# Attention and output projection of each layer in one explicit order of steps

### What is the reference?

```python
# D = 1024, S = 256 latent rows, C = 256 context rows, 2 layers, 16 experts, top 2
for l in range(DEPTH):
    last = l == DEPTH - 1
    mod = (silu_c @ w_ada[l] + b_ada[l]).reshape(B, 6, D)      # modc the same from c_ctx
    h = modulate(rmsnorm(x, g_mix[l]), mod[:, 0, None], mod[:, 1, None])
    qa, ka, va, qb, kb, vb, uc = jnp.split(h @ w_in[l], SPLIT_POINTS, axis=-1)
    # context rows the same; rotary positions on latent qa, ka, qb, kb
    p = softmax(qa k^T / 8) for each of 4 heads and 2 maps     # keys: context and latent
    o_a = diff_head_norm((p[:, :, 0] - lam * p[:, :, 1]) @ v)  # rmsnorm per head of 128
    o_b = window_sink_gqa_latent(qb, kb, vb, kb_c, vb_c, attn_sink[l])
    o_c = conv_module(uc, ...)
    x = x + mod[:, 2, None] * (jnp.concatenate([o_a, o_b, o_c], axis=-1) @ w_out[l])
    if not last:
        xc = xc + modc[2] * (...)                              # context rows: same blocks
    tokens = modulate(rmsnorm(x, g_ffn[l]), mod[:, 3, None], mod[:, 4, None])  # + context rows if not last
    s = sigmoid(tokens @ router_w)                             # best group of 4, top 2 in it
    y = sum over chosen e of combine[:, e] * ((silu(t @ w1[e]) * (t @ w3[e])) @ w2[e])
    x = x + mod[:, 5, None] * y                                # and xc, if not last
return rmsnorm(x, g_final)
```

### Which lines change?

The rule that built the order is replaced by a written list of steps for each layer. The list holds the steps of TensorE (S, T, O, A, W, C, F, B, M, and now the turned rows U and the logits L) and those of VectorE and ScalarE (N maxima, Q head squares, H head norm, D gated residual add, R squares of the rows, G the expert input rows, Z scaled logits), and each engine takes its own steps from it. T and O now name units. `OUT_ORDER` begins with the convolution blocks 6 and 7, and the wait for M stands before block 0. The last tile's second half accumulates in bank 0 and its first in bank 7, and turned rows and logits have fixed banks. Each half, and not each tile, signals its residual add, so a tile's rows can be turned half by half.

```diff
                 for m in range(2):
                     put(("S", l, step[1], m), bank=2 * (step[1] % 2) + m)
             elif step[0] == "T":
-                put(("T", l, step[1]), (4, 5))
+                for x in jobs_of(l, step[1]):
+                    put(("T", l, x), (4, 5))
             elif step[0] == "O":
-                put(("O", l, step[1]), bank=6)
+                put(("O", l, jobs_of(l, step[1])[-1]), bank=6)
             elif step[0] == "A":
-                if step[2] == 0:
-                    put(("ada", 1, step[1]), bank=7)
+                if step[1] == 0:
+                    put(("ada", 1, 0 if l == 0 else 2), bank=7)
             elif step[0] == "W":
                 if step[3] == 0:
-                    put(("wo", l) + step[1:3], bank=7)
+                    put(("wo", l) + step[1:3], bank=0 if step[1:3] == (nq - 1, 1) else 7)
             elif step[0] == "C":
                 put(("modc", 1), (4, 5))
             elif step[0] == "F":
                 put(("modf", 1, 2), (4, 5))
             elif step[0] == "B":
                 put(("lb", 1), (4, 5))
-            else:
+            elif step[0] == "M":
                 put(("MA", l, step[1]), (4, 5))
-        for step in route_steps(l):
-            if step[0] == "W":
-                put(("wo", l) + step[1:])
-            elif step[0] == "T":
-                for h in range(2):
-                    put(("h2T", l, step[1], h))
-            else:
-                put(("rt", l, step[1]))
+            elif step[0] == "U":
+                put(("h2T", l) + step[1:], bank=1 + step[2])
+            elif step[0] == "L":
+                put(("rt", l, step[1]), bank=3 + step[1])
         put(("rk", l), bank=0)
...
-OUT_ORDER = (0, 1, 2, 3, 6, 7, 4, 5)
+OUT_ORDER = (6, 7, 0, 1, 2, 3, 4, 5)
...
+STEPS = (
+    ("S0 S1 A0 A1 A2 S2 A3 T0 N2 A4 S3 T1 N3 O0 S4 T2 N4 O1 S5 T3 N5 O2 A5 O3 A6 S6 S7 T4 A7 T5 N6 DA Q0 O4 N7 C W0.0.0 W0.0.1 "
+     "H0 O5 S8 M0 S9 T6 W0.0.2 T7 W0.0.3 N8 N9 O6 W0.0.4 W0.0.5 W0.0.6 T8 O7 S10 W0.0.7 T9 N10 D0.0 O8 S11 W0.1.0 W0.1.1 N11 "
+     "W0.1.2 O9 W0.1.3 S12 W0.1.4 T10 W0.1.5 T11 N12 Q1 O10 S13 W0.1.6 W0.1.7 T12 N13 S14 D0.1 O11 N14 W1.0.0 H1 W1.0.1 O12 "
+     "S15 M1 S16 T13 W1.0.2 T14 N15 O13 W1.0.3 W1.0.4 W1.0.5 S17 N16 T15 W1.0.6 N17 O14 W1.0.7 D1.0 O15 S18 S19 W1.1.0 W1.1.1 "
+     "T16 W1.1.2 T17 N18 Q2 O16 W1.1.3 W1.1.4 N19 O17 W1.1.5 S20 W1.1.6 T18 H2 S21 W1.1.7 M2 N20 T19 D1.1 N21 O18 S22 W2.0.0 "
+     "W2.0.1 W2.0.2 W2.0.3 T20 O19 N22 W2.0.4 S23 W2.0.5 W2.0.6 T21 W2.0.7 N23 O20 D2.0 R0 W3.1.0 O21 W3.1.1 W2.1.0 W2.1.1 "
+     "W2.1.2 Q3 W2.1.3 H3 W2.1.4 W2.1.5 M3 W2.1.6 T22 W2.1.7 R1 W3.1.2 T23 W3.1.3 W3.1.4 U0.0 D2.1 G0 O22 W3.0.0 W3.1.5 U0.1 "
+     "O23 U1.0 G1 R2 W3.0.1 L0 W3.0.2 W3.0.3 W3.0.4 W3.1.6 W3.0.5 W3.0.6 W3.0.7 Z0 U1.1 W3.1.7 G2 U2.0 D3.0 U2.1 L1 D3.1 R3 "
+     "U3.0 U3.1 L2 Z1 L3 G3 Z2 Z3 "),
+    ("S0 S1 A0 A1 A2 A3 S2 T0 S3 A4 N2 A5 T1 N3 O0 S4 A6 T2 N4 O1 A7 S5 T3 DA O2 N5 W0.0.0 O3 S6 W0.0.1 T4 S7 Q0 N6 H0 F O4 M0 "
+     "S8 W0.0.2 W0.0.3 T5 W0.0.4 T6 N7 N8 O5 W0.0.5 W0.0.6 S9 T7 N9 O6 W0.0.7 D0.0 O7 S10 S11 T8 W0.1.0 T9 N10 O8 B W0.1.1 "
+     "W0.1.2 N11 O9 W1.1.0 W0.1.3 W0.1.4 W0.1.5 T10 W0.1.6 W0.1.7 W1.1.1 Q1 T11 D0.1 H1 O10 M1 W1.0.0 W1.0.1 O11 W1.0.2 W1.1.2 "
+     "W1.1.3 W1.1.4 W1.1.5 W1.0.3 R0 W1.0.4 W1.0.5 W1.0.6 W1.0.7 W1.1.6 W1.1.7 G0 D1.0 U0.0 U0.1 D1.1 R1 U1.0 G1 U1.1 L0 Z0 L1 "
+     "Z1 "),
+)
+
+
 def attention_steps(l):
 
...
+    steps = []
+    for name in STEPS[l].split():
+        what, at_ = name[0], name[1:]
+        steps.append((what, at_) if at_ in ("A", "") else (what,) + tuple(int(a) for a in at_.split(".")))
+    return steps
+
+
+def jobs_of(l, n):
+
+    return [x for x, (a, _) in enumerate(t_jobs(l)) if a == n]
...
                 def second(i):
-                    act.wait_ge(x_add[l], i + 1)
+                    act.wait_ge(x_add[l], OUT_N * (i + 1))
+                    if i == 0:
+                        wait_made(act, ("S", l, len(units) - 1, 1))
+                    if l and i == 1:
+                        wait_made(act, ("O", l, len(tj) - 1))
                     s.activation(SQ2_OF[l][i], X[:, i], ACT.Square, accum_out=ss[:, i:i + 1]).then_inc(ss2[l], 1)
-
-                for st_ in attention_steps(l):
-                    if st_[0] == "T":
-                        copy_aT(st_[1])
-                        n, m = tj[st_[1]]
-                        if n + 2 < len(units) and m == (0 if units[n][1] < BLK_A else 1):
-                            exps(n + 2)
-                    elif st_[0] == "M":
-                        mixed(st_[1])
-                for i in range(nq - 2):
-                    second(i)
-
 
                 def store_h2(i):
                     act.wait_ge(h2_done[l], i + 1)
                     act.dma_start(h2D[l].rearrange("(t p) d -> t p d", p=P)[i], H2_OF[l][:, i]).then_inc(h2_out[l], 16)
 
-                def columns(i):
-                    if i >= 2:
+                def column_half(i, h):
+                    if h == 0 and i >= 2:
                         wait_made(act, ("rt", l, i - 2))
-                    for h in range(2):
-                        key = ("h2T", l, i, h)
-                        wait_made(act, key)
-                        taken(s.activation(hTr[:, i % 2, 4 * h:4 * h + 4], bank(key).rearrange("p (b t) -> p b t", b=4), ACT.Identity), key)
-
-                second(nq - 2)
-                for st_ in route_steps(l):
-                    if st_ == ("T", max(nq - 2, 1)):
-                        second(nq - 1)
+                    key = ("h2T", l, i, h)
+                    wait_made(act, key)
+                    taken(s.activation(hTr[:, i % 2, 4 * h:4 * h + 4], bank(key).rearrange("p (b t) -> p b t", b=4), ACT.Identity), key)
+
+                for st_ in attention_steps(l):
                     if st_[0] == "T":
-                        columns(st_[1])
-                        if st_[1] < nq - 1:
-                            store_h2(st_[1])
+                        for x_ in jobs_of(l, st_[1]):
+                            copy_aT(x_)
+                        if st_[1] + 2 < len(units):
+                            exps(st_[1] + 2)
+                    elif st_[0] == "M":
+                        mixed(st_[1])
+                    elif st_[0] == "R":
+                        second(st_[1])
+                    elif st_[0] == "U":
+                        column_half(st_[1], st_[2])
+                for i in range(nq - 1):
+                    store_h2(i)
...
-                    if u == BLK_A - 1:
-
-                        dve.drain()
-                        v.tensor_tensor(G[:, l], O[i % 2][:, 0:512], O[i % 2][:, 0:512], ALU.mult)
-                        dve.drain()
-                        v.tensor_reduce(ss4[:, i % 2], G[:, l].rearrange("p (h d) -> p h d", h=4), AX.X, ALU.add).then_inc(o_ss[l], 1)
+
+                def head_squares(i):
+                    dve.drain()
+                    v.tensor_tensor(G[:, l], O[i % 2][:, 0:512], O[i % 2][:, 0:512], ALU.mult)
+                    dve.drain()
+                    v.tensor_reduce(ss4[:, i % 2], G[:, l].rearrange("p (h d) -> p h d", h=4), AX.X, ALU.add).then_inc(o_ss[l], 1)
 
                 def head_norm(i):
                     dve.wait_ge(o_rs[l], i + 1)
@@ -1699,29 +1672,35 @@
                     v.tensor_tensor(bank(key), bank(key), mix_gate(l, cnd)[:, cols], ALU.mult)
                     dve.drain()
                     taken(v.tensor_tensor(X[:, i, cols], X[:, i, cols], bank(key), ALU.add), key)
-                    if h == OUT_N - 1:
-                        dve.drain().then_inc(x_add[l], 1)
-
-                def take_dense(step):
-                    if step[0] == "A":
-                        mod_rows((1, step[1]))
-                    else:
-                        add_half(step[1], step[2])
+                    dve.drain().then_inc(x_add[l], 1)
+
+                def make_h2(i):
+                    cnd = i // 2
+                    dve.wait_ge(rs2[l], i + 1)
+                    dve.wait_ge(bc_in[l][cnd], 32)
+                    v.scalar_tensor_tensor(H2_OF[l][:, i], X[:, i], rstd[:, i:i + 1], ffn_rows(l, cnd)[:, 1], ALU.mult, ALU.mult)
+                    dve.drain()
+                    v.tensor_tensor(H2_OF[l][:, i], H2_OF[l][:, i], ffn_rows(l, cnd)[:, 0], ALU.add).then_inc(h2_done[l], 1)
+
+                def scaled_logits(i):
+                    key = ("rt", l, i)
+                    dve.wait_ge(rs2[l], i + 1)
+                    wait_made(dve, key)
+                    taken(v.scalar_tensor_tensor(e_b[:, i], bank(key)[:, 0:E_N], rstd[:, i:i + 1], LB[:, i // 2], ALU.mult, ALU.add), key)
 
                 maxima(0)
                 maxima(1)
-                ended = None
                 for st_ in attention_steps(l):
-                    if st_[0] == "T" and tj[st_[1]][1] == 0:
-                        n = tj[st_[1]][0]
-                        probs(n)
-                        if n + 2 < len(units):
```

(173 more changed lines are left out.)

### Where does the old version spend its time?

The page is one execution under the profiler, slowest core; times in us unless marked ns, Lnnn a source line. Parts: engine busy times, 40 slices in busy tenths (PEclk is TensorE's granted clock), DMA queues, the critical chain, the costliest instruction groups (busy, mean ns, idle before and its releaser), DMA issues.

```text
span 1090.2 us, 24103 instructions
## 1 busy us (share of the span) xinstructions
PE 933.9 (86%) x9092; PEld 544.0 (50%) x9092; DVE 484.4 (44%) x1195; ACT 246.0 (23%) x485; POOL 181.5 (17%) x305
## 2 busy tenths in 40 slices
PE   4999999979998599989878699999888588956796
PEld 3536445555445366756444376543554344533453
DVE  1288436466554544534333557416742522211223
ACT  2100112343332122322222130122521121211121
POOL 1110000100010144434433310001100111110011
PEclk9999999999998799999999899999998699989898
DMA  9997612780127589999999997317832699999993
GB/s 377 416 381 298 251 57 78 217 352 1 40 92 277 196 350 408 419 415 413 413 412 399 411 337 284 138 45 250 357 117 101 213 414 410 404 413 417 409 422 152
DMA packets 55694, 314.95 MB, mean 289 GB/s; under 512 B 6892, under 2 KB 11828, under 8 KB 35120
## 3 DMA queue, kind: packets, MB, share of 16 engines
q1 hardware_dynamic: 46896, 293.68, 67.8%
q0 software_dynamic: 6800, 13.52, 3.5%
q10 hardware_dynamic: 1904, 6.37, 1.5%
HBM read 307.64 MB, written 11.60 MB: 293 GB/s over the span
## 4 chain that ended last, share of the span: by engine, by line
PE 53%; DMA 33%; DVE 6%; issue 3%; DVEq 2%; ACT 1%; SPq 0%; POOL 0%; PEld 0%; POOLq 0%; ACTq 0%; PEldq 0%
PE ps L2069 49%; DMA ring<-in_w 18%; DMA area<-in_w 6%; DMA cst<-in_w 3%; DMA HT<-in_w 2%; DMA ring<-in_w_in 2%; PE ps L2352 2%; DMA ring<-in_ada 1%; DMA XG<-in_w 1%; PE ps L2173 1%; PE ps L2196 1%; PE ps L2377 0%; DMA expert_rows<-area 0%; ACT area L1255 0%; DVE area L1665 0%
## 5 line engine op out<-in xcount | busy, mean ns | idle before, releaser
L2069 PE MATMUL ps<-ring,HT 128*128 128x512 f32 (+1 forms) x576 | 253.0, 591 | 4.2 <-DMA ring<-in_w_in 2.2
L2069 PE MATMUL ps<-ring,area 128*32 128x256 f32 x3520 | 216.4, 399 | 43.4 <-issue 29.9
L2069 PE MATMUL ps<-area 128*32 128x256 f32 (+6 forms) x2072 | 182.6, 401 | 17.6 <-DVE area L1898 10.1
L2069 PEld LDWEIGHTS ps<-ring,area 128*32 128x32 f32 x3520 | 125.6, 115 | 129.5 <-issue 62.7
L2069 PEld LDWEIGHTS ps<-ring,HT 128*128 128x128 f32 x576 | 108.1, 193 | 127.1 <-issue 121.6
L2069 PEld LDWEIGHTS ps<-area 128*32 128x32 f32 (+4 forms) x2072 | 111.0, 149 | 64.2 <-issue 36.8
L1941 DVE STREAM_TRANSPOSE area<-area 128x256 f32<-128x256 f32 x63 | 28.1, 446 | 169.0 <-PE ps L2069 168.1
L1036 POOL DMA_INDIRECT area<-h_rows,area x66 | 70.5, 1069 | 102.2 <-POOL area L1034 35.5
L2069 PE MATMUL ps<-HT,ring 128*128 128x256 f32 (+1 forms) x320 | 85.8, 424 | 1.1 <-DVE HT L1469 0.7
L1506 DVE SCALAR_TENSOR_TENSOR area<-area,CW 128x512 f32<-128x512 f32 (+1 forms) x120 | 68.8, 614 | 4.0
L2069 PEld LDWEIGHTS ps<-HT,ring 128*128 128x128 f32 x320 | 59.6, 190 | 20.4 <-issue 12.6
(11 more groups left out here) (243 smaller groups left out, 881.6 us busy)
## 6 DMA issues: line engine op xcount, KB each, us to landing
ring<-in_w SPq DMA_DIRECT2D x56, 2048.0 KB, 10.8
ring<-in_w_ada SPq DMA_DIRECT2D x20, 2048.0 KB, 22.1
area<-in_w SPq DMA_DIRECT2D x20, 1024.0 KB
ring<-in_w_in SPq DMA_DIRECT2D x9, 2048.0 KB, 17.7
HT<-in_w SPq DMA_DIRECT2D x16, 1024.0 KB
area<-in_w SPq DMA_DIRECT2D x8, 2048.0 KB, 10.6
late<-in_w SPq DMA_DIRECT2D x8, 1536.0 KB
ring<-in_ada SPq DMA_DIRECT2D x4, 2048.0 KB, 19.1
```

What stands on the lines that cost most here:

```text
L2069: return t_.matmul(out, lhsT, rhs, start=first, stop=last_)
```

### How fast was the old version?

| | before |
|---|---|
| time, median of 3 (us) | 1096.37 |
| profiled execution (us) | 1092.03 |
| its span (us) | 1090.2 |
| mean granted TensorE clock | 0.944 |
| PE busy | 933.9 us, 86% |
| DVE busy | 484.4 us, 44% |
| ACT busy | 246.0 us, 23% |
| POOL busy | 181.5 us, 17% |
| DMA in the chain that ended last | 33% |
| HBM traffic | 293 GB/s over the span |

### Did it help?

Change in run time: -3.1%.

The changed kernel took 1058.61 us (median of 4 runs, 1056.98 to 1059.49) where the kernel before took 1093.95 us: a ratio of 0.9687 with a 95% interval of 0.966 to 0.9714. It is 35 us faster.

The account below looks back on a forecast made before the run. The prediction took TensorE to bound the kernel where the change acts. From 1096.4 us it took 7 and 6 us of idle time and 3 us of clock, added 2.5 us of new waits: about 1083 us, range 1073 to 1095.

Parts of the forecast that it names:

- TensorE bounds these stages: From last projections to last routed row, TensorE is busy 119.15 of 133 us in layer 0, 72.94 of 86 in layer 1.
- TensorE waits for VectorE's probabilities: Idle time of 13.9 and 13.1 us is on the path: waits for probabilities, head squares and, at the end, turned rows.
- half of TensorE's idle time would be taken back: In both layers' stages the new order fills half the idle time: 7 us in layer 0, 6 us in layer 1.
- the first softmax of each layer has nothing to hide behind: At each layer's first softmax, waiting stays because no other work can cover it; no size of its own given.
- the clock would give 3 us back: At layer 1's end, 820 to 852 us, clock 0.82 loses about 5.8 of 32 us; fewer gaps return 3 us.
- new waits would cost 2 to 3 us: The fixed in-order queues bring new waits that lose two or three us, entered in the sum as 2.5.
- The three terms together: Forecast's idle time (7 and 6 us gained), clock (3 us gained) and new waits (2.5 us lost).
- the shift is carried to the end: Behind each stage the expert weights stream starts from buffers the projections free, with gaps (DMA share 0.46), so gains carry through.
- layer 1's last projection in line and the end of each layer would matter: Layer 1 ends with the last tile in line: 9.53 and 10.59 us of matmuls, gated add, turning, 2.78 us of logits.

### Why was the prediction wrong?

It had the direction and most of the mechanism and missed the size: it forecast 1083 us, no lower than 1073, and the kernel took 1058.61. It counted on a gain of 13 us, and 35 us came.

- That TensorE bounds these stages and that no matmul is added or removed: right. Its matmuls are 9092 in both kernels, and the attention and projection stages shrank from 150.63 to 135.28 us and from 103.06 to 85.05 us.
- That TensorE waits for VectorE's probabilities, for the head squares (L1689) and for ScalarE's copy of turned rows: right but for a name. L1689 is the head norm. The squares are L1682 and L1684, and they cost by standing ahead of a unit's probabilities, 1.5 us of the longest wait (3.6 us) in layer 1.
- That half of TensorE's idle time would be taken back, 7 us in layer 0 and 6 us in layer 1: this is the step that failed first. The idle time fell from 15.45 to 3.10 us and from 14.20 to 2.81 us, 23.7 us against 13. The reason given for what should stay, that the first softmax of each layer has nothing to hide behind, did not hold in layer 0: from 198 to 216 us, around it, the longest wait listed is 1.3 us in both kernels. The idle time was 17 waits of at most 2.2 us in layer 0 and 11 of at most 3.6 us in layer 1, on VectorE and ScalarE for the most part, and the projections had enough independent matmuls to cover nearly all of them.
- That the clock would give 3 us back: mis-sized. TensorE's busy time for the same matmuls fell by 3.0 us in layer 0 and by 6.6 us in layer 1, 9.6 us in all. In layer 1 that is clock: 0.91 of 103.06 us and 0.97 of 85.05 us make an estimate of 6.7 us less lost. In layer 0 the granted clock reads 0.98 in both kernels, which leaves room for 1.7 us at most, and where the rest of the 3.0 us comes from is not shown. The forecast counted only the 32 us at layer 1's end and took back half of what was lost there. It also held idle time and clock apart. With TensorE's order left as it was in the new code and only VectorE's squares, norm and one add moved, the kernel took 1083.87 us against 1093.97 us before, and in layer 1 the stage lost 8.5 us of busy time and only 2.2 us of idle time.
- That new waits would cost 2 to 3 us: they did not come. The waits listed after the change add up to 1.6 us in layer 0 and 2.8 us in layer 1.
- The three terms together, 10.7 us of idle time, 6.6 us of busy time and 2.5 us of waits that did not come, are 19.8 of the 22 us by which the gain exceeded the forecast.
- That the shift is carried to the end because the expert weights stream starts from buffers that these projections free: the carrying is right, 397.96 and 397.04 us lie between the two stages. The reason was not tested by a run of its own.
- That layer 1's last projection in line and the end of each layer would matter: right, but it is the smaller part. With the last tile's projection, the turned rows and the logits put back behind the attention in the old order, the kernel took 1066.88 us, so the end brings 8 of the 35 us.

**The main cause** of the gain is the order of steps between the attention units, on TensorE and VectorE together. It keeps TensorE fed through each chain of maxima, exponentials, probabilities, squares and norm, and in layer 1 also at a higher clock (0.97 against 0.91): with that order in the new code, the end left as it was, the kernel is 27 us faster (1066.88 against 1094.28 us, ratio 0.9764, 0.9713 to 0.9815). The new code without the new order gains nothing: with the old list in it the kernel took 1101.59 us. And in layer 0 it is a joint order. With only VectorE's maxima, head squares and head norm put back by the old rule the kernel took 1083.99 us, and with the gated adds put back as well 1093.44 us, no faster than the kernel before (ratio 1.0, 0.9971 to 1.0028), since a held-back gated add keeps the bank that TensorE's next half needs (15.2 us of waits in layer 0). Layer 1 is less touched: with all of VectorE's steps by the old rule its stage took 89.18 us, against 103.06 us before and 85.05 us with the new order.

The Trainium skill, PSUM — Partial Sum Buffer, in "Engine vs sequencer instructions", says that the queues of VectorE, ScalarE and GpSimd are "strict FIFO" and that matmuls complete in program order. The trace of the kernel before agrees: two square steps of 0.69 us each, placed ahead of a unit's probabilities, ran first and were 1.5 of the 3.6 us for which TensorE waited.

What stays open: two changes of place were always made together (squares with norm, maxima with both), so the share of each alone was not measured, nor was the loss from the gated adds alone. Whether the new order needs the convolution-first blocks and the signal for each half was not tested. It does need more than one bank for the last tile's halves, or the order that goes with it: with both halves in one bank, and the order and adds fitted to that, the kernel took 1073.6 us. The granted clock comes from one profiled execution of each kernel, so how the 10 us of the moved squares, norm and add divide into clock and idle time rests on that one, the 10 us themselves on four runs. They also contain what the new code costs in the old order; against that, 1101.59 us, the same moves gained 18 us. In both kernels with TensorE's old order in the new code the stretch between the stages was 4 us longer (402.03 and 401.63 us) than before, for which no reason was sought.

### What carries over to other kernels?

Where in-order engines share a chain, look for the steps of the helper engine that nobody waits for yet (squares, norms, adds) standing ahead of the one that the bounding engine needs next; moving them adds no work, and here the moves of squares, norm and one add gave 10 us without touching TensorE's order. List the bounding engine's waits one by one and ask for each whether independent work can stand in it, rather than take a flat share of the idle time; then look at the granted clock behind the gaps as well. Place both engines' steps and the banks together: the last tile's projection and the logits put back behind the attention, one bank for the last tile's halves, VectorE's softmax steps by the old rule and all of VectorE's steps by it cost 8, 15, 25 and 35 us.

### What did the runs show of the hardware?

One wait of 3.6 us in layer 1 of the kernel before was paid twice, as idle time and as slow matmuls behind it. TensorE was busy 3.80 of 8 us from 812 us on; from 820 to 824 us its granted clock was 0.50, and from 815 us to the end of the stage the mean was 0.83:

```profile
815.00:850.41 35.41, 29.15 (x128) 18.01 (x130) 10.17 (x16) 6.02 (x11) 3.38 (x7) 0.83 0.37 133
```

A granted clock of 1.00 is the level of 2.4 GHz and 0.50 that of 1.2 GHz; a mean between them is a stretch that had both. With the head squares moved behind the next probabilities the same slice had 6.47 us of work and the projection behind it ran at 1.00. The kernel with VectorE by the old rule shows the same from the other side, in layer 0:

```profile
252.00:260.00 8.00, 4.87 (x11) 1.99 (x8) 3.07 (x5) 1.81 (x6) 0.00 (x0) 0.71 0.00 0
...
292.00:300.00 8.00, 4.27 (x8) 2.12 (x9) 4.99 (x15) 0.05 (x1) 1.20 (x2) 0.69 0.00 1
...
324.00:332.00 8.00, 2.73 (x4) 1.21 (x5) 4.45 (x12) 0.00 (x0) 2.53 (x4) 0.61 0.37 131
```

The Trainium skill, TensorE: Matmul & The Clock Gate, in "Part 1: The HAM clock gate (the "warmup" mystery)", says of the clock that "the default state is throttled, and activity releases the throttle". These rows agree with it: the granted clock was 0.61 to 0.71 in the slices in which TensorE stood still for long.

Idle time alone does not tell the clock, though. Layer 1's stage ran at 1.00 with 12.0 us of idle time (TensorE's old order, squares and norm moved) and at 0.97 with 2.8 us (the changed kernel). And the clock also fell where TensorE hardly waited. First the kernel with the last tile's projection, turned rows and logits put back behind the attention, layer 1, where no listed wait is above 1.5 us, then the changed kernel at the end of layer 0, where TensorE was busy throughout, from 327.7 us on with transposes of 128 columns and the logits' matmuls of 16 columns:

```profile
806.00:814.00 8.00, 7.35 (x22) 4.58 (x23) 0.04 (x1) 0.55 (x2) 0.00 (x0) 0.61 0.57 236
```

```profile
328.00:336.00 8.00, 8.00 (x57) 7.96 (x58) 3.02 (x6) 2.74 (x6) 1.21 (x3) 0.74 1.00 402
```

So how much clock a given gap costs can't be read off its length from these runs.
